# Last stage of a hybrid retention and attention layer: another order of head work and weight splits on ScalarE and VectorE

**Trace summary.** The page is one execution under the profiler, slowest core; times in us unless marked ns, Lnnn a source line. Parts: engine busy times, 40 slices in busy tenths (PEclk is TensorE's granted clock), DMA queues, the critical chain, the costliest instruction groups (busy, mean ns, idle before and its releaser), DMA issues.

```text
span 488.0 us, 5106 instructions; the slowest of 8 cores (479.2 to 488.0 us)
## 1 busy us (share of the span) xinstructions
PE 443.5 (91%) x1972; PEld 339.3 (70%) x1972; DVE 255.6 (52%) x270; ACT 278.3 (57%) x380; POOL 186.8 (38%) x107
## 2 busy tenths in 40 slices
PE   2987998989999999999686999999899999998696
PEld 0111566767888888888475888887788888786475
DVE  0245536552345334145886277547583244576965
ACT  2894776652434341238677768739936553666830
POOL 0005110043665474000815565607977591413000
PEclk9998599899999999999979999999999999999899
DMA  7999269642432421288946444657555476799741
GB/s 227 297 322 338 86 213 308 215 190 73 154 116 86 148 101 66 106 258 285 269 192 226 172 143 146 230 132 266 162 179 210 152 279 257 236 310 342 279 171 44
DMA packets 22644, 97.39 MB, mean 200 GB/s; under 512 B 2646, under 2 KB 6616, under 8 KB 13658
## 3 DMA queue, kind: packets, MB, share of 16 engines
q1 hardware_dynamic: 21600, 96.42, 58.8%
q10 hardware_dynamic: 1020, 0.64, 0.6%
HBM read 88.67 MB, written 8.39 MB: 199 GB/s over the span
## 4 chain that ended last, share of the span: by engine, by line
PE 56%; DMA 15%; DVE 9%; ACT 9%; issue 5%; POOL 4%; SPq 1%; POOLq 0%; ACTq 0%; DVEq 0%
PE ps L1342 39%; PE ps L1610 9%; DMA w_raw<-stream_dram 8%; DVE w_lo L983 6%; DMA ada<-ada_dram 5%; ACT w_hi L631 4%; PE ps L1354 3%; PE ps L1385 3%; DMA hn_raw<-h_rows 2%; PE ps L1376 2%; ACT soft L853 1%; POOL w_lo L556 1%; POOL xh L562 1%; DVE ada_rows L1040 1%; POOL hn_lo L618 1%
## 5 line engine op out<-in xcount | busy, mean ns | idle before, releaser
L631 ACT CAST w_hi<-w_raw 128x2048 fp32r<-128x2048 f32 x62 | 118.1, 1913 | 38.5 <-DMA w_raw<-stream_dram 38.3
L983 DVE TENSOR_TENSOR w_lo<-w_raw,w_hi 128x2048 fp32r<-128x2048 f32 x43 | 114.8, 2687 | 33.4 <-ACT w_hi L631 33.2
L556 POOL TENSOR_TENSOR w_lo<-w_raw,w_hi 128x2048 fp32r<-128x2048 f32 x19 | 90.2, 4750 | 107.8 <-ACT w_hi L631 107.8
L1342 PE MATMUL ps<-w_hi,own_hi 128*128 128x512 f32 x120 | 50.5, 421 | 5.8 <-DVE w_lo L983 4.5
L1342 PE MATMUL ps<-w_lo,own_hi 128*128 128x512 f32 x120 | 48.6, 405 | 0.0
L1342 PE MATMUL ps<-w_hi,own_lo 128*128 128x512 f32 x120 | 48.3, 403 | 0.0
L618 POOL TENSOR_TENSOR hn_lo<-hn_raw,hn_hi 128x512 fp32r<-128x512 f32 x20 | 33.9, 1716 | 24.8 <-ACT hn_hi L912 24.8
L1385 PE MATMUL ps<-ada,vec_cols 128*2 128x512 f32 x64 | 30.8, 640 | 10.7 <-DMA ada<-ada_dram 10.6
L562 POOL TENSOR_TENSOR xh<-xh,mod_rows 128x1024 f32<-128x1024 f32 x9 | 21.5, 2386 | 48.2 <-DVE xh L1023 48.2
L1342 PEld LDWEIGHTS ps<-w_hi,own_hi 128*128 128x128 f32 x120 | 23.8, 198 | 14.5 <-DVE w_lo L983 5.8
L1610 PE MATMUL ps<-p_hi,hn_hi 128*128 128x512 f32 x80 | 31.3, 391 | 0.3 <-DVE p_lo L1250 0.3
(11 more groups left out here) (217 smaller groups left out, 944.5 us busy)
## 6 DMA issues: line engine op xcount, KB each, us to landing
w_raw<-stream_dram SPq DMA_DIRECT2D x62, 1024.0 KB, 7.5
ada<-ada_dram SPq DMA_DIRECT2D x8, 1024.0 KB, 20.9
xh<-tokens_dram SPq DMA_DIRECT2D x10, 512.0 KB, 3.9
h_rows<-xh SPq DMA_DIRECT2D x10, 512.0 KB, 2.6
hn_raw<-h_rows SPq DMA_DIRECT2D x20, 256.0 KB, 3.7
kv_rows<-kvst SPq DMA_DIRECT2D x10, 256.0 KB, 2.1
k_raw<-kv_rows SPq DMA_DIRECT2D x1, 1280.0 KB, 8.1
v_raw<-kv_rows SPq DMA_DIRECT2D x1, 1280.0 KB, 11.6
```

The source lines that it names most:

```text
L556: pool.tensor_tensor(w[SLOT[n]][1][:], w_raw(n), w[SLOT[n]][0][:].bitcast(F32), ALU.subtract).then_inc(w_lo_pool, 1)
L631: act.copy(w[SLOT[n]][0][:], w_raw(n)).then_inc(w_hi, 1)
L983: dve.tensor_tensor(w[SLOT[n]][1][:], w_raw(n), w[SLOT[n]][0][:].bitcast(F32), ALU.subtract).then_inc(w_lo_dve, 1)
L1342: ins = pe.matmul(out, stat[a], mov[b], start=start and k == 0 and i == 0, stop=stop and k == len(terms) - 1 and i == 2)
```

**Old kernel.**

| what | before |
|---|---|
| time, median of 3 runs | 491.53 us (488.55 to 493.65) |
| the profiled execution | 490.2 us, span 488.0 us on its slowest core (core 7) |
| spans of the 8 cores | 479.2 to 488.0 us |
| TensorE matmul busy | 443.5 us (91%) |
| VectorE busy | 255.6 us (52%) |
| ScalarE busy | 278.3 us (57%) |
| GpSimd busy | 186.8 us (38%) |
| chain that ended last | TensorE 56%, DMA 15%, VectorE 9%, ScalarE 9% |

**Reference program.**

```python
o = rms_norm(o_f + o_b)                                   # per head, 512 wide
y_ret = o.reshape(B, L, RET_V_W) * jax.nn.silu(gate_flat)
y = jax.nn.sigmoid(mg_ret) * (y_ret @ w_o_ret) + jax.nn.sigmoid(mg_att) * (y_att @ w_o_att)
out = y @ w_out
x_new = x + gate[:, None] * out
```

**Change tried.** On VectorE the gated row of head 3 (`gate_y(3)`) and the rest of head 2 (`low_y(2)`) come before the splits of pieces 12 and 13, where they came after them, the gated row first. On ScalarE the cast of head 2 (`high_y(2)`) comes before the casts of pieces 12 and 13, and that of head 3 (`high_y(3)`) before those of 14 and 15. Piece 10 leaves `POOL_LO`, so VectorE splits it, right before piece 11. TensorE's list, the loads and all sizes stay.

```diff
 POOL_LO = ({0, 1, N_AQ, N_AQ + 2} | {n for n in range(N_GATED + 4, N_RG) if (n - N_GATED) % 3} | {N_RG}
-           | {n for n in range(N_RG + 2, N_WV) if (n - N_RG) % 2} | {N_WV + n for n in (2, 5, 10)})
+           | {n for n in range(N_RG + 2, N_WV) if (n - N_RG) % 2} | {N_WV + n for n in (2, 5)})
...
             high_y(1)
             high_late(10, 11)
             squares_y(3)
+            high_y(2)
             high_late(12, 13)
-            high_y(2)
-            high_late(14, 15)
             high_y(3)
-            high_late(16, 17)
+            high_late(14, 15, 16, 17)
...
             low_late(9)
             low_y(1)
             gate_y(2)
-            low_late(11)
+            low_late(10, 11)
             norm_y(3)
+            gate_y(3)
+            low_y(2)
             low_late(12, 13)
-            low_y(2)
-            gate_y(3)
-            low_late(14, 15)
             low_y(3)
-            low_late(16, 17)
+            low_late(14, 15, 16, 17)
```

**Outcome.** The kernel needs nearly the same time, 0.47% less.

| what | before | after |
|---|---|---|
| time, median | 491.62 us (22 runs) | 489.85 us (22 runs) |
| ratio to before, 95% interval | | 0.9953 (0.9933 to 0.9974) |
| profiled execution, span of its slowest core | 490.2 us, 488.0 us (core 7) | 489.22 us, 487.4 us (core 3) |
| spans of the 8 cores | 479.2 to 488.0 us | 474.4 to 487.4 us |
| TensorE, VectorE, ScalarE, GpSimd busy | 443.5, 255.6, 278.3, 186.8 us | 443.7, 256.2, 278.2, 182.2 us |

The ratio is a gain of 2.3 us (0.0047 x 491.62), with an interval of 1.3 to 3.3 us.

What follows compares the result with a forecast made beforehand. TensorE's wait for head 3's gated row goes, then VectorE and late loads bound the merge, so 3.5 us reach the output projection. Less some allowance for a lower clock, it took 3.2 us: 488.3 us, range 485.0 to 491.4.

Steps and rivals of the forecast that it cites:

- The wait for the gated row goes: Before head 3's turn on TensorE: gated row ready near 449.9, before out 1 ends near 452; 4.30 us idle goes.
- Weight piece 10, split by VectorE and not GpSimd, saves 1.1 us at TensorE's wait for it: At TensorE's wait for piece 10: VectorE's split ends at 446.4, where GpSimd held TensorE until 447.55; about 1.1 us earlier.
- VectorE and the loads stop the gain at the merge, 3.5 us earlier: Merges stand behind late-loaded piece 17's split, ending at 468.7, not 472.2; 3.5 us of gain reach the output projection.
- The clock gives back up to 1.7 us: At the output projection, behind 2 to 3 us idle: if the clock falls again, up to 1.7 us goes back.
- The gain in head 2's output product from the full clock, 1.5 us: Out 2 and out 3 start some 4.4 us earlier and lose no clock, worth about 1.5 us more.

Runs made afterwards that it cites:

- second profile: The whole change, unaltered, run and profiled again on another chip against the kernel before: ratio 0.9968 (0.9928 to 1.0009).

**Why the prediction came out right, and which term was too small.**

**Main cause.** The new order lets head 3's gated row pass VectorE's splits of two weight pieces (12 and 13), so TensorE's wait of 4.30 us for that row is gone, and the merge of the two branches, which the output projection waits for, comes 3.60 us earlier (24.25 us after head 2's gated row in place of 27.85, mean of 8 cores). A lower granted clock of TensorE in the output projection, behind 1.9 to 3.0 us of new idle time, then takes 2.00 us back: from the second merge to the last residual product 15.31 us in place of 13.31. What is left, 1.60 us in those eight cores' profile, is the measured gain of 2.3 us (1.3 to 3.3) within its interval.

- *The wait for the gated row goes: right.* The prediction said that the row would come well before TensorE finished the output product of head 1. Head 3's row now starts 5.68 us after head 2's, where it was 13.45 (means of 8 cores), and no wait for it is left on any core. With this reordering alone, and piece 10 left to GpSimd, the kernel took 0.9941 (0.9912 to 0.997) of the time before; that is already a gain as large as the whole change's (0.9953), as far as the intervals tell.
- *Weight piece 10, split by VectorE and not GpSimd, saves 1.1 us at TensorE's wait for it: right there (the wait of 1.19 us is gone), and worth nothing at the merge.* Without the new order it gave 0.9965 (0.9935 to 0.9994) and shortened the stage by 0.93 us. On top of the new order the merge came no earlier (24.25 us with it, 24.18 without). TensorE only finished the product of head 3's output weights earlier and then stood idle.
- *VectorE and the loads stop the gain at the merge, 3.5 us earlier: right.* The prediction had the merges behind the split of piece 17, whose load lands late. TensorE itself was done with head 3's output product 21.87 us after head 2's gated row, about 6 us earlier than before, and only 3.60 us of that reached the merge; in the trace the first merge starts when the split of piece 17 ends. With the merges put ahead of the splits of pieces 16 and 17 the second merge came another 1.7 us earlier (22.58 us).
- *The clock gives back up to 1.7 us, of which 0.3 was put into the sum: this is the mis-sized term.* It took 2.00 us, and 2.07 in a second profile (15.38 less 13.31); on all 16 cores of the two profiles that stretch was longer than before, by 1.1 us or more, and at most by 2.6 us, so the upper end of 1.7 was too low as well. The prediction sized the new idle time well (2 to 3 us; measured 1.9 to 3.0 on the eight cores), but left it open whether the clock would fall behind it, and put most of its weight on no fall. It fell on all 16 cores. On the slowest core the granted clock was 0.78 from the second merge on (0.78 to 0.89 on the eight cores), with the output products of heads 2 and 3 now at 1.00: the low clock that the change took away from head 2's product came back in the projection. That TensorE's clock is what this term is was shown by filling the idle time: with 12 matmuls of no use in it (2.7 us) the stretch from the second merge was back at 13.47 us, with a granted clock of 1.00 on all eight cores, and the kernel took 0.9917 (0.9873 to 0.9961) of the time before.
- *The gain in head 2's output product from the full clock, 1.5 us: right in kind, without effect on the end,* since the merge was held by VectorE and not by TensorE. The sum left it out for that reason.

Predicted were 488.3 us (3.2 us less than the 491.53 then known), measured 489.85. The stage gained 1.6 us (1.1 in the second profile, and the kernel 2.3) where 3.2 was forecast; in the first profile 0.1 us more at the merge and 1.7 us more for the clock than the 0.3 allowed for make up that difference. The stated range, 485.0 to 491.4 us, reached almost to no gain at all, so that the time lay in it says less for the sum than the terms do.

**What stays open.** Which pattern of work and idle time lets the clock fall. With 5 useless matmuls (1.1 us) in the idle time the stretch from the second merge stayed at 15.14 us, and one core needed 15.03 us though it waited only 0.72 us for the first merge and 0.67 us for the second; a core of the run with 12 matmuls waited the same and needed 13.44. With the order alone 1.32 and 0.67 us were no harm on one core (13.40 us) while the same on another ended in 15.02. The Trainium skill, in TensorE: Matmul & The Clock Gate, under "Part 1: The HAM clock gate", calls the window in which the chip watches TensorE free-running, so that the same kernel can be hit differently from run to run. Those pairs of cores with the same waits and unlike times agree with that; no run here shows the cause. So whether piece 10's move costs the whole change something, as the stretch from head 2's gated row to the last residual product suggests (37.96 us for the order alone against 39.56 and 40.10), rests on one profile of the order alone, and the ratios of the two, 0.9941 and 0.9953, don't tell them apart.

**What to carry to other kernels.**

When a wait is taken away in the middle of a stage, ask where the engine will stand idle instead and in what clock it will leave that place; here 1.9 to 3.0 us of new idle time cost 2.00 us of clock. The 4.3 us it replaced had cost about as much: by an estimate 2.1 us in the mean, from a granted clock of 0.80 to 0.87 over the 13.2 to 14.3 us from head 3's turn to the second merge. So that price belongs in the sum and not among the risks. Read the next bound in each engine's list: work that the last stage needs should not stand behind splits that wait for a late load. Two parts that each gain alone can gain less together, when both shorten the way to the same later wait: here the stage gained 3.20 us by the order alone, 0.93 us by piece 10's move alone, and 1.60 us by both (1.06 in a second profile).

**What the runs showed of the hardware.**

- Work that serves nothing made a stage faster: 12 matmuls in TensorE's idle time took the stretch from the second merge to the last residual product from 15.31 to 13.47 us, with a granted clock of 1.00 in place of 0.78 to 0.89 on the eight cores. The gain of the whole kernel over the change alone isn't clear of noise (0.9917, 0.9873 to 0.9961, against 0.9953, 0.9933 to 0.9974).
- In the kernel before, VectorE's split of piece 11 took 3.89 us beside GpSimd's split of piece 10; the two splits together took 4.48 us on VectorE once GpSimd had none.

```profile
442.82 4.58 POOL L556 TENSOR_TENSOR w_lo<-w_raw,w_hi 128x2048 fp32r<-128x2048 f32 x1 [13.90 <-ACT w_hi L631]
```

VectorE's split started at 445.67 and ended at 449.56; GpSimd's ran from 442.82 to 447.40, and a split of 2.29 us, as VectorE's others took, that begins at its end would end at 449.69. The Trainium skill, in SBUF — State Buffer, under "Who interferes with whom", says that a VectorE instruction with two SBUF inputs and a GpSimd instruction that reads SBUF block each other, the later one until the first is done. The row agrees to 0.13 us, and on the other seven cores of this profile, where the split took 3.26 to 4.26 us, its end lies within 0.16 us of such a sum.
